# One layer of a hybrid decoder: the first projection tile from undivided rows, the samples' scan states on GpSimd, the final norm in rows block by block

## The diff under test

Three places are changed.

- Start: the gains and the page table get a semaphore of their own. VectorE multiplies x by the gains into a new tile G; projection tile 0 reads G instead of H, and VectorE scales its result by the reciprocal root while it copies it from PSUM (a copy that ScalarE made). Tiles 1 to 21 read H as before. The waits for the small inputs (now eight, without the gains) of TensorE and VectorE stand behind this part.
- Samples' states: the 14 operations are issued on GpSimd, which waits for the copies that ScalarE makes of the samples' inputs (`ris_ready`). Page loads of sample 1 wait for the prompt's skip term instead of the states. The gated unit runs chunk by chunk, and only its second chunk waits for the samples' part.
- End: TensorE turns x to rows (tokens on partitions) before the gathers arrive. Per block VectorE adds the two expert rows and x, ScalarE squares and sums along the row in one operation and takes the root, VectorE takes the reciprocal of 104 numbers and writes a diagonal tile, and a matmul of the block's rows with that diagonal both scales and turns them. VectorE and ScalarE multiply by the gains on the way out of PSUM, half of the features each. The output leaves in ten transfers of 128 x 4 runs of 104 numbers. Twelve matmuls with no reader stand between the turns of x and the blocks.

Left out of the diff: declarations and renames of semaphores, and where the small-input waits of GpSimd, ScalarE and TensorE go from nine transfers to eight.

```diff
+        XR = [BIG[0:TB, STAGE_AT[2] + 1024 * j:STAGE_AT[2] + 1024 * j + 1024] for j in range(N_TB)]
+        DG = [LATE[0:TB, 128 * j:128 * j + TB] for j in range(2)]
+        sum_sq, rstd_rows = small[0:TB, 227:232], small[0:TB, 232:237]
...
+        G = Z[:, 14:22, :]
...
-            sp.dma_start(gains[:], io["gains"]).then_inc(small_in, 16)
+            sp.dma_start(gains[:], io["gains"]).then_inc(gains_ptab_in, 16)
             sp.dma_start(prm[:], io["prm"]).then_inc(small_in, 16)
             sp.dma_start(BT, io["BT"]).then_inc(small_in, 16)
             sp.dma_start(CT, io["CT"]).then_inc(small_in, 16)
-            sp.dma_start(ptab[:], io["ptab"]).then_inc(ptab_in, 16)
-            sp.wait_ge(ptab_in, 16)
+            sp.dma_start(ptab[:], io["ptab"]).then_inc(gains_ptab_in, 16)
+            sp.wait_ge(gains_ptab_in, 32)
...
-            sp.wait_ge(hs_ready, 1)
+            sp.wait_ge(skip_ready, ST)
...
-            for k in range(0, KD, 2):
-                sp.wait_ge(norm_ready, 2 * KD + k + 2)
-                sp.dma_start(io["o_yT"][:, k:k + 2, :], H[:, k:k + 2, :]).then_inc(y_out, 16)
-            sp.wait_ge(y_out, KD // 2 * 16)
+            for j in range(N_TB):
+                for half in range(2):
+                    if half:
+                        sp.wait_ge(hs_copied, 3 * N_TB + j + 1)
+                    else:
+                        sp.wait_ge(norm_ready, 2 * KD + j + 1)
+                    part = (slice(None), slice(4 * half, 4 * half + 4), slice(TB * j, TB * j + TB))
+                    sp.dma_start(io["o_yT"][part], H[part]).then_inc(y_out, 16)
+            sp.wait_ge(y_out, 2 * N_TB * 16)
...
-            pool.wait_ge(hs_ready, 1)
+            pool.wait_ge(ris_ready, SN)
+            pool.wait_ge(ang_ready, 3)
+
+            def row(k):
+                return spar[:, k, :].unsqueeze(2).broadcast_to([P, SN, NB])
+
+            def madd(dst, terms):
+                t0, t1 = stmp[:, 0], stmp[:, 1]
+                for n, (k, x, sub) in enumerate(terms):
+                    step(pool.tensor_tensor(t0 if n == 0 else t1, x, row(k), ALU.mult))
+                    if n:
+                        last = n == len(terms) - 1
+                        step(pool.tensor_tensor(dst if last else t0, t0, t1, ALU.subtract if sub else ALU.add))
+
+            madd(hlast[:, :, 0, 1:], [(ABR, h0[:, :, 0], 0), (ABI, h0[:, :, 1], 1),
+                                      (CR, RIs[:, :, 0], 0), (CI, RIs[:, :, 1], 1)])
+            madd(hlast[:, :, 1, 1:], [(ABR, h0[:, :, 1], 0), (ABI, h0[:, :, 0], 0),
+                                      (CR, RIs[:, :, 1], 0), (CI, RIs[:, :, 0], 0)])
+            pool.sem_inc(hs_ready, 1)
+
+            pool.wait_ge(skip_ready, ST)
...
-            for t in range(3):
+            act.wait_ge(z_ready, 1)
+            for t in range(1, 3):
                 z_copy(t)
...
             for j in range(N_TB):
-                act.wait_ge(x_ready, j + 1)
-                act.activation(H[:, :, TB * j:TB * j + TB], X[:, :, TB * j:TB * j + TB], ACT.Square)\
-                    .then_inc(sq_ready, 1)
-            for c in range(2):
-                act.wait_ge(ms_ready, 3 + c)
-                a, b = (0, 416) if c == 0 else (416, T)
-                act.activation(rstd[:, a:b], bank[4 + c][:, 0:b - a], ACT.Sqrt, bias=epsb[:], scale=1.0 / D)\
+                act.wait_ge(half_turned, 2 * N_TB + 2 * j + 1)
+                act.activation(XR[j][:, 0:512], bank[2 * (j % 2)][0:TB, :], ACT.Copy).then_inc(hs_copied, 1)
+
+            def high_block(j):
+
+                act.wait_ge(half_turned, 4 * N_TB + 2 * j + 2)
+                for k in range(4, KD):
+                    mm = act.activation(H[:, k, TB * j:TB * j + TB], bank[5 + 2 * (j % 2)][:, (k - 4) * TB:(k - 3) * TB],
+                                        ACT.Copy, scale=gains[:, 2, k:k + 1])
+                mm.then_inc(hs_copied, 1)
+
+            for j in range(N_TB):
+                act.wait_ge(sum_ready, j + 1)
+                act.activation(SECOND[j], XR[j], ACT.Square, accum_out=sum_sq[:, j:j + 1]).then_inc(sq_ready, 1)
+                act.wait_ge(sq_ready, 2 * KD + j + 1)
+                act.activation(rstd_rows[:, j:j + 1], sum_sq[:, j:j + 1], ACT.Sqrt, bias=epsb[0:TB], scale=1.0 / D)\
                     .then_inc(rms_ready, 1)
+                if j >= 2:
+                    high_block(j - 2)
+            high_block(N_TB - 2)
+            high_block(N_TB - 1)
...
-            dve.memset(ones[:], 1.0).then_inc(dve_const, 1)
-            dve.wait_ge(small_in, 9 * 16)
-            dve.wait_ge(consts_done, 3)
+            dve.memset(ones[:], 1.0).then_inc(ones_rows_ready, 1)
+            dve.wait_ge(gains_ptab_in, 32)
+            for k in range(KD):
+                dve.wait_ge(x_in[k // 2], 16)
+                mm = dve.tensor_scalar(G[:, k, :], X[:, k, :], gains[:, 0, k:k + 1], None, ALU.mult)
+            mm.then_inc(ones_rows_ready, 1)
             dve.wait_ge(ms_ready, 1)
             rms_vector(dve, step, 0, lambda k: X[:, k, :], lambda k: H[:, k, :])
-
-
-
+            dve.wait_ge(z_done, 1)
+            dve.wait_ge(norm_ready, KD)
+            for c, (a, b) in enumerate(CHUNKS):
+                mm = dve.tensor_tensor(Z[:, Z_ORDER[0], a:b], bank[c][:, 0:HALF], rstd[:, a:b], ALU.mult)
+            mm.then_inc(z_ready, 1)
+
+
+
+            dve.wait_ge(small_in, 8 * 16)
+            dve.wait_ge(consts_done, 3)
...
-            dve.wait_ge(ris_ready, SN)
...
-            madd(hlast[:, :, 0, 1:], [(ABR, h0[:, :, 0], 0), (ABI, h0[:, :, 1], 1),
-                                      (CR, RIs[:, :, 0], 0), (CI, RIs[:, :, 1], 1)])
-            madd(hlast[:, :, 1, 1:], [(ABR, h0[:, :, 1], 0), (ABI, h0[:, :, 0], 0),
-                                      (CR, RIs[:, :, 1], 0), (CI, RIs[:, :, 0], 0)])
-            dve.sem_inc(hs_ready, 1)
...
-            def add_block(j):
-
-                for half in range(2):
-                    dve.wait_ge(half_turned, 2 * N_TB + 2 * j + half + 1)
-                    x = X[:, 4 * half:4 * half + 4, TB * j:TB * j + TB]
-                    mm = dve.tensor_tensor(x, x, bank[2 * (j % 2) + half][:, 0:4 * TB]
-                                           .rearrange("p (k t) -> p k t", k=4), ALU.add)
-                mm.then_inc(x_ready, 1)
+            def sums(j):
+                dve.wait_ge(both_in[j], 32)
+                step(dve.tensor_tensor(HS[j], HS[j], SECOND[j], ALU.add))
+                dve.wait_ge(hs_copied, 2 * N_TB + j + 1)
+                dve.tensor_tensor(XR[j], XR[j], HS[j], ALU.add).then_inc(sum_ready, 1)
+
+            def scale_rows(j):
+                dve.wait_ge(rms_ready, 4 + j + 1)
+                step(dve.reciprocal(rstd_rows[:, j:j + 1], rstd_rows[:, j:j + 1]))
+                if j >= 2:
+                    dve.wait_ge(half_turned, 4 * N_TB + 2 * (j - 1))
+                dve.tensor_scalar(DG[j % 2], identity[0:TB, 0:TB], rstd_rows[:, j:j + 1], None, ALU.mult)\
+                    .then_inc(x_ready, 1)
+
+            def gain_block(j):
+                dve.wait_ge(half_turned, 4 * N_TB + 2 * j + 1)
+                dve.tensor_tensor(H[:, 0:4, TB * j:TB * j + TB],
+                                  bank[4 + 2 * (j % 2)][:, 0:4 * TB].rearrange("p (k t) -> p k t", k=4),
+                                  gains[:, 2, 0:4].unsqueeze(2).broadcast_to([P, 4, TB]), ALU.mult)\
+                    .then_inc(norm_ready, 1)
...
-                dve.wait_ge(both_in[j], 32)
-                dve.tensor_tensor(HS[j], HS[j], SECOND[j], ALU.add).then_inc(sum_ready, 1)
+                dve.wait_ge(half_turned, 2 * N_TB + 2 * j + 2)
+                dve.tensor_copy(XR[j][:, 512:1024], bank[2 * (j % 2) + 1][0:TB, :]).then_inc(xr_high, 1)
+            for j in range(N_TB):
+                sums(j)
                 if j >= 1:
-                    add_block(j - 1)
-            add_block(N_TB - 1)
-            rms_vector(dve, step, 2, lambda k: X[:, k, :], lambda k: H[:, k, :])
+                    scale_rows(j - 1)
+                if j >= 2:
+                    gain_block(j - 2)
+            scale_rows(N_TB - 1)
+            gain_block(N_TB - 2)
+            gain_block(N_TB - 1)
...
             def z_tile(t):
                 if t == 0:
+                    pe.wait_ge(ones_rows_ready, 2)
                     pe.wait_ge(rms_ready, 2)
                 pe.wait_ge(w_in[t % 2], 16 * (t // 2 + 1))
                 if t >= 2:
                     pe.wait_ge(z_ready, t - 1)
                 for k in range(KD):
-                    if t == 0:
+                    if t == 1:
                         pe.wait_ge(norm_ready, k + 1)
                     for c, (a, b) in enumerate(CHUNKS):
-                        mm = pe.matmul(bank[2 * (t % 2) + c][:, 0:HALF], W_RING[:, t % 2, k, :], H[:, k, a:b],
+                        mm = pe.matmul(bank[2 * (t % 2) + c][:, 0:HALF], W_RING[:, t % 2, k, :], (H if t else G)[:, k, a:b],
```

(66 more changed lines are left out.)

## What the kernel has to compute

```python
def rms_norm(x, g):
    y = x * rsqrt(mean(x * x, axis=-1, keepdims=True) + RMS_EPS)
    return y * g

h = rms_norm(x, norm_attn_g)
z = h @ w_in                      # split into the inputs of all mixers
# S5 branch, complex states; for a sample, one step from its state h0:
bu[:, 0] += abar * h0             # complex product, then bu is its state
y = Re(h @ c) + d_skip * u
g = gelu(y)
out = g * sigmoid(g @ w_glu + b_glu)
...
x = x + merged @ w_out
x = x + hier_moe(rms_norm(x, norm_ffn_g))    # top 2 of 16 experts per token
y = rms_norm(x, norm_final_g)
```

## Baseline

| what | value |
| --- | --- |
| time, median of 3 runs | 1046.85 us (1046.33 to 1047.88) |
| profiled execution: time, span | 1046.84 us, 1045.2 us |
| TensorE, VectorE, ScalarE, GpSimd busy | 930.3, 580.0, 258.5, 267.5 us |
| chain that ended last | TensorE 62%, VectorE 24%, DMA 5%, issue 4% |
| granted TensorE clock, 0 to 16.4 us / 16.4 to 24.1 / 24.1 to 33.4 / 33.4 to 47.4 | 1.00 / 0.82 / 0.78 / 1.00 |
| mean busy share of the DMA engines, 1009 to 1026 us | 0.90 |
| last output transfers, issue to landing | 2.7 us |

### One profiled run, no edit

One profiled execution on the slowest core, in us unless ns is written; L12 is line 12 of the kernel. 1 busy time (PEld: TensorE's weight loads), 2 busy tenths in 40 slices (PEclk: granted clock), 3 DMA queues, 4 the chain that ended last, 5 costly groups with the idle time before them and its releaser, 6 DMA issues.

```text
span 1045.2 us, 14150 instructions
## 1 busy us (share of the span) xinstructions
PE 930.3 (89%) x4998; PEld 644.6 (62%) x4998; DVE 580.0 (55%) x982; ACT 258.5 (25%) x569; POOL 267.5 (26%) x285
## 2 busy tenths in 40 slices
PE   4999989978699999899999979989973999999934
PEld 3787767745456666688888858868752333333314
DVE  2698799798565777498999970001145121112116
ACT  3111221221455666322112111211140111111102
POOL 3020084500334441013243512220002132222040
PEclk9999999986799999799999989999995999999967
DMA  8332111110557777115322612291121699999563
GB/s 321 127 115 88 61 60 41 61 63 1 166 161 235 252 224 261 56 56 197 116 70 83 238 31 71 90 366 61 61 82 29 230 334 342 342 334 336 189 163 122
DMA packets 57266, 162.97 MB, mean 156 GB/s; under 512 B 14364, under 2 KB 33325, under 8 KB 51957
## 3 DMA queue, kind: packets, MB, share of 16 engines
q1 hardware_dynamic: 41685, 130.39, 35.9%
q0 software_dynamic: 15520, 31.79, 10.3%
HBM read 197.46 MB, written 18.58 MB: 207 GB/s over the span
## 4 chain that ended last, share of the span: by engine, by line
PE 62%; DVE 24%; DMA 5%; issue 4%; ACT 2%; SPq 2%; POOL 1%; DVEq 0%; POOLq 0%; ACTq 0%
PE bank L1937 11%; PE bank L1528 10%; PE bank L1777 6%; PE bank L1862 6%; PE bank L1963 5%; DVE BIG L1214 5%; PE bank L1725 5%; DVE BIG L1210 3%; PE bank L1786 3%; DMA BIG<-in_w_o 2%; PE bank L1670 2%; PE bank L1540 2%; DVE BIG L1195 2%; DVE WORK L1196 2%; PE bank L1680 2%
## 5 line engine op out<-in xcount | busy, mean ns | idle before, releaser
L1777 PE MATMUL bank<-H,BIG 128*128 128x260 f32 x768 | 175.3, 387 | 1.2 <-ACT AUX L869 1.2
L1528 PE MATMUL bank<-H,BIG 128*128 128x260 f32 x704 | 159.8, 388 | 7.8 <-DVE H L716 7.8
L1777 PEld LDWEIGHTS bank<-H,BIG 128*128 128x128 f32 x768 | 147.2, 192 | 25.4 <-issue 1.8
L1528 PEld LDWEIGHTS bank<-H,BIG 128*128 128x128 f32 x704 | 134.7, 193 | 33.1 <-issue 12.4
L1937 PE MATMUL bank<-BIG,H 128*64 (+1 forms) x512 | 114.4, 600 | 1.8 <-issue 1.8
L434 POOL DMA_DIRECT2D BIG<-in_cmp x128 | 69.6, 544 | 133.0 <-issue 100.7
L1937 PEld LDWEIGHTS bank<-BIG,H 128*64 128x64 f32 x512 | 37.1, 139 | 75.7 <-issue 75.7
L1786 PE MATMUL bank<-BIG 128*128 128x260 f32 x320 | 76.2, 390 | 2.1 <-DVEq L1313 1.3
L1725 PE MATMUL bank<-BIG,AUX 128*64 128x256 f32 x512 | 70.6, 398 | 3.5 <-DMA BIG<-in_cmp 3.5
L1786 PEld LDWEIGHTS bank<-BIG 128*128 128x128 f32 x320 | 62.0, 194 | 12.4 <-DVEq L1313 1.4
L1862 PE MATMUL bank<-WORK,BIG 128*128 128x260 f32 x256 | 60.2, 395 | 5.1 <-DMA BIG<-in_w_o 5.1
(11 more groups left out here) (415 smaller groups left out, 1379.8 us busy)
## 6 DMA issues: line engine op xcount, KB each, us to landing
BIG<-in_w_gu SPq DMA_DIRECT2D x16, 2048.0 KB, 9.7
BIG<-in_cmp POOLq DMA_DIRECT2D x128, 128.0 KB, 3.5
BIG<-in_cmp SPq DMA_DIRECT2D x128, 128.0 KB, 3.3
BIG<-in_w_d SPq DMA_DIRECT2D x16, 1024.0 KB, 8.5
BIG<-in_w_m SPq DMA_DIRECT2D x24, 512.0 KB, 3.4
BIG<-in_w_z SPq DMA_DIRECT2D x22, 512.0 KB, 3.4
y_rows<-WORK SPq DMA_DIRECT2D x16, 512.0 KB, 8.9
o_win<-BIG SPq DMA_DIRECT2D x2, 2048.0 KB, 9.3
```

Source lines behind the costliest of these rows:

```text
L1528: mm = pe.matmul(bank[2 * (t % 2) + c][:, 0:HALF], W_RING[:, t % 2, k, :], H[:, k, a:b], start=(k == 0), stop=(k == KD - 1))
L1777: mm = pe.matmul(bank[c][:, 0:HALF], W_RING[:, b, k, :], H[:, k, lo:hi_], start=(k == 0), stop=(k == KD - 1))
```

## Timing with the edit

Run time went down by 1.2%.

The kernel takes 1035.4 us (median of 4 runs, 1033.65 to 1036.4) against 1046.72 before (the three runs of the table above and a fourth), with a ratio on record of 0.9878, 95% interval 0.9858 to 0.9899. The ratios of this text are those on record and can lie a little off the quotient of the two medians, which is 0.9892 here. The profiled execution took 1036.4 us, with a span of 1034.7 us. It is faster, 11.3 us where 14.8 were forecast, and the time lies inside the range of 1027 to 1039.

A forecast was written before the change was run, and what follows sets the result against it. At the start the path was taken as norm, projection tiles, first scan; at the end, last sum to output. Start 8.3, states -0.7 and end 7.2 sum to 14.8 us saved, so 1032 us, range 1027 to 1039.

The forecast's parts named there:

- a start of 8.3 us: First norm and projection tiles: tile 0 begins at 17.3 instead of 24.1, 6.8 us, plus most of 2.3; 8.3 in all.
- a loss of 0.7 in the states: Samples' states on GpSimd: ready 1.5 us later, half covered by the gated unit's first chunk; 0.7 us lost.
- an end of 7.2: Last sum to finished output: norm in rows by blocks has the output ready near 1034.9 instead of 1042.1; 7.2 saved.
- most of what it had lost to a low clock: Projection tile 0: 9.3 us at clock 0.78 after 7.8 us idling, against 7.0 for the next; most of 2.3 back.
- 0.55 us per operation on GpSimd: Samples' states: estimate for 96 elements with the semaphore, from 2.13 us for 520; 14 operations take 7.7 us.
- about 6.5: End, in rows: two adds of 1.23, square near 1, root, reciprocal and diagonal 0.8, matmuls 1, gains near 1.
- matmuls 1 us: End, in rows: the matmuls' share of the stretch of about 6.5 us, put at 1 us.
- 2.5 us for queueing behind VectorE's load and ScalarE's gain copies: End: VectorE's 3.5 us per block exceeds the spacing of the gathers and ScalarE's gain copies queue up; costs 2.5 us.
- The rival: Output stores: 5120 runs at 144 ns need 46 us from about 1015 on, kernel 1061 us; slower given 0.04.

## Looking back

### Why the prediction was right, and what it mis-sized

The main cause of the 11.3 us is two gains at the two ends of the program: at the start projection tile 0 no longer waits for the norm, and at the end the norm is worked out block by block and no longer over all tokens after the last block. With the start alone the kernel took 1042.2 us against 1047.7 (ratio 0.9944, interval 0.9915 to 0.9973), with the end alone 1042.4 (0.9958, 0.9936 to 0.9979); together 1035.4 and, run again, 1034.75 (0.9878 and 0.9885). By their ratios the two parts alone make about 10 us and the whole 12 to 13. The intervals leave room for the difference; the samples' states, never run alone, may be the rest.

The forecast of 1032 us added a start of 8.3 us, a loss of 0.7 in the states and an end of 7.2. It was 3.4 us too low.

- **Start, forecast 8.3 us, traced 7.3, and less in other traces.** The forecast let tile 0 begin at 17.3 us and gave it back most of what it had lost to a low clock. The mechanism was right: tile 0 began at 17.4 instead of 24.1 us and took 7.3 us instead of 9.3, its granted clock at 1.00 after 1.0 us of idling instead of 0.78 after 7.8. With nothing but the waits moved (1044.2 us) tile 3 began 3.05 us earlier, so the tile beside the reciprocal was worth the larger part of the 7.3 in this trace. What the sum left out is the load of tile 2's weights. It is issued when tile 0 ends, at 24.7 us, and lands 8.0 us later, while the DMA engines are 0.83 busy with the constants and pages asked for earlier; before, nothing had waited for it. TensorE waited 1.0 us for it in one trace of the changed kernel, 1.8 in another, and 2.3 in the trace with the start alone, where the tile then ran at a mean clock of 0.81 and took 9.0 us: there the start gave 5.1 us. Counted two tiles later, with what the clock took from them, the four traces that have the whole start are 7.3, 5.8, 5.1 and 2.0 us ahead of the kernel before.
- **Samples' states, forecast 0.7 us lost, traced 0.5 gained.** The forecast took 0.55 us per operation on GpSimd, from a row of 2.13 us for 520 elements that it called an add; that row is a multiplication, and the adds of this size took 1.56 us. The estimate was too high: the 14 operations took 6.1 us, or 0.44 each with the semaphore, against 0.29 on VectorE. Against the prompt's last skip term (the D times input that is added to the scan's output) they began 2 us earlier, so the states came as long after it as before (4.2 us), and the gated unit, whose first chunk no longer waits for them, began 1.2 us sooner after the states; its matmuls then took 0.7 us longer, at a granted clock of 0.77 and not 0.82. From the skip term to the last sigmoid of the gated unit it was 17.2 us before, 16.7 after, and 14.8 and 16.4 in two more traces with this part, 17.0 to 18.1 in four without it. That is about 1.5 us between the means of the two groups; this part was not run alone.
- **End, forecast 7.2 us, traced 6.6, in other terms.** From the first gather to the end of the span it was 43.4 us before and 36.8 after: 1.2 us of it lie ahead of the last block's first add (24.0 and 22.8 us), 5.0 from that add to the last output value (16.3 and 11.3, forecast 9.2), 0.4 in the last store. Only the 5.0 are what the forecast's 7.2 stood for. The 1.2 are mostly the arrival of the gathers: up to the last block's first add it took 22.5 to 24.8 us over eight traces whatever the kernel, so that the 6.6 came so near the 7.2 is in part luck. The adds, the square, the root and the diagonal took what was forecast (4.5 us against 4.3; the terms written down add to 6.3 us and not to the "about 6.5" that was used). The term "matmuls 1 us" was the mis-sized one: a block took 3.5 us, at a granted clock of 0.50, and three blocks queued for 10.6 us. Most of this is the clock: with four more matmuls without a reader before the first block and four between the blocks, each 0.87 us, the clock stayed at 1.00, a block took about 2.0 us, still twice the term, and the last block's first add to the end fell from 14.0 to 11.0 us. So the clock costs 3 us of this last stretch (one trace against two of the changed kernel). It is not shown that the kernel gains them: from the first gather to the end that trace was only 0.7 us shorter (35.7 against 36.4 us), since its gathers came 2.3 us later, and the times are 1034.3 against 1034.75 us, with a spread of 1029 to 1039.
- **An error on the other side made up for part of it.** The forecast had 2.5 us for queueing behind VectorE's load and ScalarE's gain copies. In the chain of the changed kernel's last 30 us no such queue stands, only the last gain copies themselves (2.8%); TensorE's matmuls and the gathers have 35.6% each. From the last diagonal to the last output value it was 6.8 us where the forecast had 2, and without the 2.5 on the other side the end would have been mis-sized by 4.6 us and not by 2.1. That is luck, too.
- **The rival, that 5120 output runs of 416 bytes would cost 144 ns each and 46 us in all, did not come.** The 144 ns were the mean of packets of some 3 KB. In the stretch of the new stores (1016 to 1034.7 us) a packet took 24 ns: 5280 packets with 2.13 MB took 129 us of DMA engine time, where 576 packets with the same 2.13 MB had taken 84 us before (1037 to 1045.2 us). So the small runs do cost, half as much again, but that is 45 us over 16 engines, under 3 us each and spread over 18 us, and the ten transfers landed in 2.2 to 4.1 us. The Trainium skill, "DMA: Bandwidth & Descriptors", Specifications, asks for at least 512 bytes for line rate. The trace agrees: 2.13 MB in 129 us is 16.5 GB/s for an engine, in 84 us it is 25.
- **Unforeseen: 2.8 us lost between 762 and 812 us in the changed kernel's first trace,** in untouched lines. The stretch from the sums of squares to the first token gather took 31.6 us there and in one other kernel, 29.7 in six others, the same kernel run again among them. It goes with the granted clock (0.59 against 0.69); what sets the clock there is not shown. It is a large part of what lies between the forecast of 1032 and the 1036.4 us of that execution; the same kernel's other times went down to 1031.9.

The Trainium skill, "TensorE: Matmul & The Clock Gate", What's actually happening, says that the engine's default is the throttled state and that activity releases it. The traces agree in part: 0.50 is the lower level, 1.2 GHz, and it came behind pauses of TensorE, 7.8 us ahead of tile 0 before the change and 3.7 us ahead of the first block at the end after it. But activity alone did not release it here: in the changed kernel TensorE was busy for 13.7 of the 14.0 us from 1017 to 1031 and stayed at 0.50, and in the same kernel run again for 10.2 of the 10.5 us from 1016 to 1026.5, at 0.50 too. The same page's section HAM oscillation describes matmuls that run cold after each wait for a DMA, with waits of about 3 to 5 us. Here a shorter wait of 2.3 us, with the start alone, was followed by a tile 2 at a mean clock of 0.81; behind waits of 1.0 and 1.8 us it ran at 1.00.

### What to carry to other kernels

Scaling by a per-token factor commutes with a matmul over features, so the matmul can run on undivided rows while the factor is still computed, and the factor goes into the copy out of PSUM; then ask which load is next, for the wait moves there. Count TensorE work behind a gap of several us at half speed, here to the end of the program, and if one fills the gap with idle matmuls, measure one of them first: too few leave the clock low, too many stand before the real ones. When a change touches both ends of a long program, judge each part by its own stretch of the trace, fixed before the run, and look at the stretches beside it as well: here 3.0 us gained in one stood against 2.3 lost in the one ahead, and untouched stages alone moved by 2 to 3 us from trace to trace.

### What the runs showed of the hardware

- Behind a wait of 2.3 us for a load the next tile ran at a mean granted clock of 0.81 (9.0 us instead of 7.3), behind one of 1.0 us at 1.00. Behind a wait of 1.9 us the tile also took 9.0 us; behind one of 1.8 us the tile itself ran at 1.00 and the two tiles behind it took 15.9 us instead of 14.2, at 0.72 from 42 to 48 us. Whether the wait or something nearer brought that is not shown.
- A clock that had fallen to 0.50 stayed there through 14.0 us, 1017 to 1031 in the changed kernel, in 13.7 of which TensorE was busy with float32 matmuls of 128x104 by 104.
- Output packets of 416 bytes took 24 ns of a DMA engine each; packets of some 3.7 KB took 146 ns.
- A float32 matmul of 128x128 by 512 columns takes 0.87 us at full clock and stands in the trace as two records of 0.43. Eight transposes of 104x128 blocks had taken 0.88 us in all before; eight float32 matmuls of 128x104 by 104 that do the same turn and scale take 1.93 us, and 3.5 at half clock.
- Operations of 128x96 float32 with two inputs took 0.35 to 0.39 us on GpSimd and 0.26 on VectorE, closer than the large ones (128x520), 2.1 us (multiplication) and 1.6 (addition) against 0.69.
